# Late expert rows of a mixture of experts: three passes by weighted one-hot products, earlier gathers, all joins on VectorE

## The edit

The last pass of expert 14 is added by one-hot products too, so three passes go that way and nine one-hot tiles are built, transposed and copied instead of six. Five of its six products stand ahead of the last expert's second pass, and its rows are scaled ahead of the last expert's first multiply. The gathers wait for the writes up to expert 13 and for the gate and up products of expert 14. VectorE does the joins of all three token tiles, ahead of the second pass's multiply where the last expert has two passes; GpSimd's additions and one weighing are gone. The one-hot halves are compared over 64 columns and broadcast in the addition. Loads of the gate rows start after the gate and up products of expert 13.

```diff
@@ -401,7 +403,7 @@
             load_down(2, 2)
             for e in range(SETS, NE):
                 reload(e % SETS, e)
-            sp.wait_ge(S("downed"), 14 * PASSES + 1)
+            sp.wait_ge(S("gated"), turn(0, PREV))
             sp.dma_start(g2rows.rearrange("p a b -> p (a b)"),
                          modd[5].rearrange("s d -> (s d)").partition_broadcast(P)).then_inc(S("g2_in"), 16)
             for h in range(2):
@@ -771,12 +772,13 @@
             last.then_inc(S("first_sorted"), 1)
             gate_up(0, 0, 1)
             pe.wait_ge(S("onehots_done"), 1)
-            for i in range(2 * NT):
-                last = tr(bank[1 + 2 * (i // 4)][:, (i % 4) * P:(i % 4) * P + P], onehots[:, i // NT, i % NT, :],
-                          ident[:, :])
+            for i in range(3 * NT):
+                last = tr(bank[(1, 3, 7)[i // 4]][:, (i % 4) * P:(i % 4) * P + P],
+                          onehots[:, i // NT, i % NT, :], ident[:, :])
             last.then_inc(S("late_ready"), 1)
             sorted_columns(0)
             transposes(0)
+            pe.wait_ge(S("late_copied"), 3)
             for t in range(1, 6):
                 sorted_columns(t)
             pe.wait_ge(S("int_done"), 1)
@@ -792,16 +794,25 @@
                     if j < 2:
                         down(j, i + 1, turn(PASSES, e), turn(PASSES - 1, e))
                     transposes(turn(0, e + 1))
+
+            def late_part(part, t, h):
+                half = slice(HALF * h, HALF * h + HALF)
+                return mm(late_bank(t)[:, h, :], late_T[half, part, t, :], late_y[half, part, min(t, 1), :],
+                          start=(part == 0), stop=(part == 2))
+
+            for t, h in ((0, 0), (0, 1), (1, 0), (1, 1), (2, 1)):
+                pe.wait_ge(S("held_scaled"), min(t, 1) + 1)
+                late_part(0, t, h)
             expert_rest(0, LAST, 5)
             down(0, 6, turn(PASSES, LAST), turn(PASSES - 1, LAST))
-            pe.wait_ge(S("late_copied"), 2)
+            late_part(0, 2, 0)
             for t in range(NT):
-                for part, ready in ((0, "held_scaled"), (1, "last_scaled")):
-                    pe.wait_ge(S(ready), min(t, 1) + 1)
-                    for h in range(2):
-                        half = slice(HALF * h, HALF * h + HALF)
-                        last = mm(late_bank(t)[:, h, :], late_T[half, part, t, :],
-                                  late_y[half, part, min(t, 1), :], start=(part == 0), stop=(part == 1))
+                pe.wait_ge(S("held_scaled"), min(t, 1) + 3)
+                for h in range(2):
+                    late_part(1, t, h)
+                pe.wait_ge(S("last_scaled"), min(t, 1) + 1)
+                for h in range(2):
+                    last = late_part(2, t, h)
                 last.then_inc(S("late_added"), 1)
@@ -1000,9 +1011,9 @@
             A(warm[:, 0:1], epsc[:, :], ACT.Silu)
 
             act.wait_ge(S("late_ready"), 1)
-            for i in range(2):
-                n = 4 - 2 * i
-                A(late_T.rearrange("p a t c -> p (a t c)")[:, 512 * i:512 * i + n * P], bank[1 + 2 * i][:, 0:n * P],
+            for i in range(3):
+                n = (4, 4, 1)[i]
+                A(late_T.rearrange("p a t c -> p (a t c)")[:, 512 * i:512 * i + n * P], bank[(1, 3, 7)[i]][:, 0:n * P],
                   ACT.Copy).then_inc(S("late_copied"), 1)
 
             def gate(at):
@@ -1071,29 +1082,29 @@
                     expert_rest(i * 2 + y, y)
                     gate(turn(0, i * 2 + y + 1))
                     last_pass(i * 2 + y, y)
-            expert_rest(NE - 2, 0)
-            last_pass(NE - 2, 0)
+            expert_rest(PREV, 0)
+            act.wait_ge(S("downed"), turn(PASSES, PREV) + 1)
+            A(ystage[:, 0, :], bank[4][:, :], ACT.Copy).then_inc(S("evacuated"), 1)
             gate(turn(0, LAST))
 
-            def weigh(t, k):
+            def weigh(t):
                 act.wait_ge(S(f"picked_in{t}"), 32)
-                A(picked[:, t, k, :], picked[:, t, k, :], ACT.Copy,
-                  scale=wts[:, 3 * k + t:3 * k + t + 1]).then_inc(S("weighed"), 1)
+                A(picked[:, t, 0, :], picked[:, t, 0, :], ACT.Copy, scale=wts[:, t:t + 1]).then_inc(S("weighed"), 1)
...
@@ -1555,29 +1559,33 @@
             dve.sem_inc(S("turned"), 1)
             dve.wait_ge(S("first_sorted"), 1)
             cp(xs[:, :, :], bank[2][:, :].rearrange("p (k j) -> p k j", k=KD)).then_inc(S("x_staged"), 1)
-            pos, start, from_held = g1.rearrange(flat)[:, 0:6], r2[:, 1, LAST:LAST + 1], r2[:, 0, 0:1]
-            held_w, last_w, held_at = (g.rearrange(flat)[:, 0:6] for g in (g2, g3, g4))
-            last_at = sel[:, 2, 0:6]
-            v(stt(from_held, start, -float(HALF), off[:, LAST:LAST + 1], ALU.add, ALU.max))
-            d(ts(held_at, pos, from_held, None, ALU.subtract))
-            v(ts(held_w, pos, from_held, None, ALU.is_ge))
-            d(ts(last_w, pos, start, None, ALU.is_ge))
-            v(stt(mk[:, 0, 0:6], held_w, float(PAIRS), pos, ALU.mult, ALU.max))
+            pos, off_last = g1.rearrange(flat)[:, 0:6], off[:, LAST:LAST + 1]
+            start_prev, start_last, from_held = r2[:, 1, PREV:PREV + 1], r2[:, 1, LAST:LAST + 1], r2[:, 0, 0:1]
+            marks, held = r1.rearrange(flat), sig.rearrange(flat)
+            late = marks[:, 36:42]
+            v(stt(from_held, start_last, -float(HALF), off_last, ALU.add, ALU.max))
+            for i, bound in ((18, start_prev), (24, off_last), (30, from_held), (12, start_last)):
+                d(ts(marks[:, i:i + 6], pos, bound, None, ALU.is_ge))
+            d.settle()
+            d(tt(marks[:, 0:6], marks[:, 18:24], marks[:, 24:30], ALU.subtract))
+            v(tt(marks[:, 6:12], marks[:, 30:36], marks[:, 12:18], ALU.subtract))
+            v(tt(late, marks[:, 0:6], marks[:, 30:36], ALU.add))
+            d(tt(held[:, 0:18].rearrange("p (a b) -> p a b", a=3), marks[:, 0:18].rearrange("p (a b) -> p a b", a=3),
+                 wts[:, 0:6].unsqueeze(1).broadcast_to([P, 3, 6]), ALU.mult))
+            d(stt(mk[:, 0, 0:6], late, float(PAIRS), pos, ALU.mult, ALU.max))
+            for part, bound in enumerate((start_prev, from_held, start_last)):
+                d(ts(held[:, 18 + 6 * part:24 + 6 * part], pos, bound, None, ALU.subtract))
+            v(tt(marks[:, 18:24], late, wts[:, 0:6], ALU.mult))
             d(cp(src_u[:, 0:6], mk[:, 0, 0:6]))
-            d(tt(held_w, held_w, wts[:, 0:6], ALU.mult))
-            v(tt(last_w, last_w, wts[:, 0:6], ALU.mult))
-            d(ts(last_at, pos, start, None, ALU.subtract))
-            d(tt(wts[:, 0:6], wts[:, 0:6], held_w, ALU.subtract))
-            v(tt(held_w, held_w, last_w, ALU.subtract))
-            dve.wait_ge(S("count_done"), 1)
-            counts = count_row.unsqueeze(1).broadcast_to([P, 2, HALF])
-            for part, at, weight in ((0, held_at, held_w), (1, last_at, last_w)):
+            v(tt(wts[:, 0:6], wts[:, 0:6], marks[:, 18:24], ALU.subtract))
+            dve.wait_ge(S("tri_done"), 3)
+            for part in range(3):
                 for t in range(NT):
-                    o = onehots[:, part, t, :].rearrange("p (h j) -> p h j", h=2)
-                    second = tri[:, :].rearrange("p (h j) -> p h j", h=2)
-                    d(ts(o, counts, at[:, t:t + 1], weight[:, t:t + 1], ALU.is_equal, ALU.mult))
-                    v(ts(second, counts, at[:, 3 + t:4 + t], weight[:, 3 + t:4 + t], ALU.is_equal, ALU.mult))
-                    v(tt(o, o, second, ALU.add))
+                    one, two, n = tri[:, 0:HALF], tri[:, HALF:P], 6 * part + t
+                    d(ts(one, count_row, held[:, 18 + n:19 + n], held[:, n:n + 1], ALU.is_equal, ALU.mult))
+                    v(ts(two, count_row, held[:, 21 + n:22 + n], held[:, n + 3:n + 4], ALU.is_equal, ALU.mult))
+                    one, two = (x.unsqueeze(1).broadcast_to([P, 2, HALF]) for x in (one, two))
+                    v(tt(onehots[:, part, t, :].rearrange("p (h j) -> p h j", h=2), one, two, ALU.add))
             dve.sem_inc(S("onehots_done"), 1)
             multiply(0)
             for t in range(6):
@@ -1585,12 +1593,21 @@
             dve.wait_ge(S("hs_copied_a"), 6)
             dve.wait_ge(S("hs_copied_v"), 6)
             dve.wait_ge(S("pad_done"), 1)
-            with dve.Fori(0, NE - 1) as e:
+            def to_next(e):
                 expert_rest(e)
                 nxt = dve.value_load(off_i[0:1, bass.ds(e + 1, 1)], min_val=0, max_val=PAIRS)
                 stage_x(nxt)
                 turn_over(turn(PASSES, e))
+
+            with dve.Fori(0, PREV) as e:
+                to_next(e)
                 multiply(turn(0, e + 1))
+            to_next(PREV)
+            dve.wait_ge(S("g2_in"), 48)
+            dve.wait_ge(S("evacuated"), turn(PASSES, PREV) + 1)
+            for g in range(2):
+                tt(late_y[:, 0, g, :], ystage[:, 0, :], g2halves[:, g, :], ALU.mult).then_inc(S("held_scaled"), 1)
+            multiply(turn(0, LAST))
 
```

(97 more changed lines are left out.)

## The computation

```python
def _moe(h, router_w, router_b, w_gate, w_up, w_down):
    ...                          # top-1 group of experts, top-2 experts in it, weights w
    gates = jnp.sum(jax.nn.one_hot(expert, N_EXPERTS, dtype=jnp.float32) * w[..., None], axis=1)
    hg = jnp.einsum('td,edf->tef', h, w_gate)
    hu = jnp.einsum('td,edf->tef', h, w_up)
    act = jax.nn.silu(hg) * hu * gates[..., None].astype(h.dtype)
    return jnp.einsum('tef,efd->td', act, w_down)

    # in the layer, and behind it
    x = x + gate2 * moe_out.reshape(x.shape)
    y_prompt = _rmsnorm(xp, final_norm_w)
```

## The kernel as it stood

| What | Value |
|---|---|
| Median of three runs (lowest, highest) | 588.38 us (586.31, 592.21) |
| Profiled execution, its span | 588.75 us, 587.0 us |
| PE, VectorE, ScalarE, GpSimd busy | 493.6, 226.4, 146.5, 111.9 us |
| DMA over the span | 281 GB/s |
| Write of the last rows of expert 14 issued; first gather | 543.37 us; 551.39 us |
| A token tile's join on VectorE, three steps | 1.28 + 1.22 + 1.22 us |
| One weighing of 1024 columns on ScalarE | 1.15 us |
| 12 late products (24 instructions) behind the last down product | 5.42 us from 573.06 us |

### Profiler output for the unedited kernel

How to read it: one execution, slowest core, us unless ns; L and a number is a source line. 1 busy time by engine, 2 the same in 40 slices (tenths; PEclk the granted TensorE clock), 3 DMA queues, 4 the chain that set the end, 5 groups by cost and what they waited for, 6 DMA issues and landing times. The chain is left out here.

```text
span 587.0 us, 8130 instructions
## 1 busy us (share of the span) xinstructions
PE 493.6 (84%) x2958; PEld 248.4 (42%) x2959; DVE 226.4 (39%) x542; ACT 146.5 (25%) x281; POOL 111.9 (19%) x185
## 2 busy tenths in 40 slices
PE   1869889999869999969978998888797798777864
PEld 1225579664669544558522332233232232222221
DVE  2689964999941203753611010110000000000086
ACT  3546862720238300330201000110000000001042
POOL 2000511988930124105000000000000000000341
PEclk9998989999979999975989999899998899888988
DMA  8990140838498960207999967389999999999732
GB/s 291 351 393 10 45 154 2 294 136 308 149 383 316 380 250 0 108 2 292 419 421 418 421 251 306 159 319 412 427 420 425 419 424 424 423 428 414 223 125 108
DMA packets 38147, 165.10 MB, mean 281 GB/s; under 512 B 2760, under 2 KB 3528, under 8 KB 32352
## 3 DMA queue, kind: packets, MB, share of 16 engines
q1 hardware_dynamic: 31408, 146.32, 63.2%
q10 hardware_dynamic: 4288, 10.33, 4.6%
q0 software_dynamic: 2416, 7.98, 3.8%
HBM read 153.28 MB, written 11.34 MB: 280 GB/s over the span
## 5 line engine op out<-in xcount | busy, mean ns | idle before, releaser
L706 PE MATMUL psum<-arena 128*64 128x512 f32 x672 | 158.5, 627 | 22.4 <-DVE arena L1510 10.6
L706 PEld LDWEIGHTS psum<-arena 128*64 128x64 f32 x672 | 52.0, 144 | 117.5 <-issue 105.8
L719 PE MATMUL psum<-arena 128*64 128x512 f32 x336 | 80.7, 623 | 18.0 <-ACTq L1038 14.3
L1515 DVE TENSOR_TENSOR arena<-arena,psum 128x256 f32<-128x256 f32 x21 | 8.8, 420 | 188.3 <-ACT arena L1011 188.3
L1765 POOL DMA_INDIRECT arena<-sorted_outputs,src_u x6 | 5.8, 961 | 279.9 <-DMA sorted_outputs<-arena 278.4
L719 PEld LDWEIGHTS psum<-arena 128*64 128x64 f32 x336 | 26.3, 144 | 65.9 <-issue 65.9
L1011 ACT ACTIVATE arena<-psum 128x256 f32<-128x256 f32 x21 | 8.0, 383 | 151.9 <-PE psum L706 130.2
L635 PE MATMUL psum<-arena 128*128 128x512 f32 x96 | 41.5, 592 | 0.0
L635 PEld LDWEIGHTS psum<-arena 128*128 128x128 f32 x96 | 18.2, 190 | 22.3 <-issue 22.0
L505 PE MATMUL psum<-arena 128*128 128x388 f32 x64 | 24.1, 527 | 0.8 <-ACT arena L874 0.8
L463 PE MATMUL psum<-arena 128*2 128x512 f32 x64 | 17.3, 690 | 8.4 <-DMA arena<-in_w_mod 8.4
(11 more groups left out here) (315 smaller groups left out, 647.8 us busy)
## 6 DMA issues: line engine op xcount, KB each, us to landing
arena<-in_w_gate SPq DMA_DIRECT2D x16, 2048.0 KB, 16.6
arena<-in_w_up SPq DMA_DIRECT2D x16, 2048.0 KB, 21.6
arena<-in_w_down SPq DMA_DIRECT2D x16, 2048.0 KB, 20.8
arena<-in_w_mod SPq DMA_DIRECT2D x12, 2048.0 KB, 14.9
arena<-in_w_in SPq DMA_DIRECT2D x3, 2048.0 KB, 18.5
sorted_outputs<-arena ACTq DMA_DIRECT2D x38, 128.0 KB, 7.1
arena<-in_w_out SPq DMA_DIRECT2D x2, 2048.0 KB, 13.7
arena<-modulation_rows ACTq DMA_DIRECT2D x3, 1024.0 KB, 10.3
```

The lines of the kernel that those rows point to most:

```text
L706: last = mm(bank[0][HALF * t:HALF * t + HALF, :], xs[:, k, :], gu[:, :, k, t * 256:t * 256 + 256], start=(k == 0), stop=(k == KD - 1))
L719: last = mm(bank[4][HALF * h:HALF * h + HALF, :], hiddenT[:, s * P + t * HALF:s * P + t * HALF + HALF], dn[:, 2 * t + s, h * 512:h * 512 + ...
```

## On the chip

Slower: a run takes 1.1% more time than it did.

The changed kernel takes 593.74 us (median of 26 runs) against 586.79 us of the kernel before (26 runs). The ratio is 1.0114, 95% interval 1.0084 to 1.0143: slower by about 6.7 us. Executions fall into a faster and a slower state; every ratio here compares executions in the faster one alone, while the times are medians of all. The profiled execution has a span of 590.3 us against 587.0.

What follows compares the result with a forecast made beforehand. The prediction took the last down product to be held back by VectorE at the end. A tail gain of about 3 us against a start loss of 1.6 (-3.1 + 1.6 = -1.5 us) gave 586.8 us, between 583.8 and 590.

Steps and rivals of the forecast that it cites:

- The gathers should start near 543: Kernel's end: gathers feeding the joins, without the wait for expert 14's write, start near 543 instead of 551.39, landing before 552.7.
- Three joins, then the last down product near 566, 2 us earlier: Kernel's end: three VectorE joins of about 3.75 us run to 564; multiply, transposes and copy put the product near 566.
- About 3.6 us instead of 5.20: Last down product's duration: its idle time shrinks to short pieces, so it runs faster, gaining another 1.5 us.
- The other five fit into a gap: Kernel's end: five of the late products fit into a gap; only one more stands behind the last down product.
- One more late product of 0.43 us: Kernel's end: one more late product stands behind the last down product and adds 0.43 us.
- The loop starts about 1.6 us later: Kernel's start: nine one-hot tiles, three more transposes and one more copy delay the loop 1.6 us, reaching the end nearly whole.
- The way to the other side: Kernel's end: gathers and gate-row load collide with last weight loads; joins end 3 us later, PE's clock falls: about 590 us.

## Review

### Why the prediction was wrong

The prediction said 586.8 us, a gain of 1.5 us; the change costs about 6.7 us (ratio 1.0114, interval 1.0084 to 1.0143). The main cause is that the gathers did not start earlier. Three joins in a row, released as late as before, now stand ahead of the last expert's second multiply, and the transposes, the copy and the last down product wait behind them. The end of the kernel, counted from ScalarE's SiLU in the last expert's first pass, grew from 37.15 to 43.76 us. Releasing the gathers ahead of that SiLU, and nothing else, brought it to 36.84 us and the time to 588.49 us (ratio 1.0044, 1.0002 to 1.0086). What remains fits the longer start, where nine one-hot tiles are built instead of six.

- **"The gathers should start near 543": the step that failed.** It reckoned with the write of expert 13's rows as the last thing that the gathers wait for. They also wait for a count that ScalarE gives, where the last expert has two passes or fewer, in a branch behind the SiLU of its first pass. The first gather started 1.54 us behind that SiLU before the change and 1.52 us behind it after. The trace of the kernel before named the write of expert 14's rows as the releaser; the write and ScalarE's count came nearly together, and the change took away only the one. The changed kernel's trace names ScalarE's line, and so does that of the kernel before with nine one-hot tiles, whose end is the old one: its first gather started 1.52 us behind the SiLU.
- **"Three joins, then the last down product near 566, 2 us earlier".** It started 4.8 us later, counted from the SiLU (22.89 instead of 18.08 us). Before, the multiply ran ahead of the second join, the transposes beside it, and only a copy stood behind it. Now a third join of 3.7 us and the chain of multiply, transposes and copy (from 567.47 to the down product's start at 569.43) stand behind one another. Moving the joins alone into the kernel before made its end 6.1 us longer (ratio 1.0108, 1.001 to 1.0206).
- **"About 3.6 us instead of 5.20" for that product.** It took 6.18 us. The joins left PE idle for 3.10 us ahead of the transposes and 0.80 behind them, and the mean granted clock in the product was 0.59; before, PE idled 0.89 and 3.70 us there, and the clock was 0.70. With the gathers released early PE idled 0.80 us ahead of the product, the clock was 1.00 and it took 3.65 us. The weight loads in it followed each other every 0.43 us there and, for most of the product, every 0.85 us in the changed kernel, the upper and the lower of the clock's two levels. So the mechanism held where its condition, early gathers, was given; in the changed kernel it was not. Why the clock stayed low for longer than before, after no more idle time, is open.
- **"The other five fit into a gap".** The five late products took 4.54 us (mean granted clock 0.62, behind 3.36 us of idle PE) and delayed the last expert's second pass. Before them, VectorE held its first multiply for 2.43 us, for the gate rows, which let it start scaling only at 547.80 though their loads were issued from 521.22 on. The second pass started 7.78 us behind the SiLU, not 2.53. The joins hid this, but it was a second hold: with the joins put back alone the time stayed at 593.4 us (ratio 1.012, 1.0042 to 1.0198), where 2.03 us of the delay was a VectorE addition that met one of GpSimd's. With the five products and the scaling moved as well the time came to 591.66 us (1.0057, 1.0014 to 1.01), with the last down product at 18.09 us as before.
- **"One more late product of 0.43 us".** The products behind the last down product took 6.27 us instead of 5.42, twice that term; at granted clock 1.00 in both, so the clock is not why.
- **"The loop starts about 1.6 us later": right as far as the runs go.** Against the profile that it was worked out from it was 2.26 us (21.91 instead of 19.65): a one-hot tile took 0.90 us and not 0.82, while the transposes and the copy cost the 0.7 us reckoned (11.52 instead of 10.81 us from the first transpose to the second expert). A second profile with six tiles shows 20.61 us, and against that it was 1.3. That this delay reaches the end is not shown by itself. Nine tiles alone in the kernel before gave a ratio of 1.006 (1.0016 to 1.0104), but with an end that was longer too. The 1.0044 (1.0002 to 1.0086) that remained with early gathers, about 2.6 us, fits it.
- **The way to the other side** named late rows and joins that end 3 us later. The joins did end late, but through ScalarE's order: the gathers themselves landed as fast as before (median 5.7 us, before 5.8). The gate rows did land late, as it said: their 256 KB loads, issued earlier and beside the last weight loads, took a median 25.0 us to landing instead of 13.2, and VectorE waited for them. The gathers landed late only where they were early: 8.4 us, so the first join began 5.1 us behind the SiLU. Even with the forecast's early gathers the end was only 0.3 us shorter than before the change, not 3 us.

### What to carry to other kernels

A wait for several counts shows only the one that came last. Before reckoning with an earlier start, list every count the engine waits for, and where in the program order of the other engine each is given. A count that another engine gives behind a wait of its own moves only when it is moved itself. Work moved onto an engine ahead of a step of the critical chain delays that chain unless the work's own inputs come earlier too: two more joins of 3.7 us ahead of the multiply moved the last down product 4.8 us back here, and 0.4 us where their gathers came early. Look for a second hold close behind the first before undoing one part.

### What the runs showed of the hardware

VectorE and GpSimd held each other up. An addition of two SBUF operands over 1024 columns took VectorE 1.22 us alone. In the changed kernel with the joins put back it took 3.25 us when GpSimd's addition had started 0.79 us ahead of it (2.95 us from 568.50); VectorE's then ended 1.09 us behind GpSimd's end. In the kernel before, where VectorE's addition started first (566.22 against 566.29), it kept 1.23 us and GpSimd's took 3.37 us, where its next two steps took 2.68. By the Trainium skill, "SBUF — State Buffer", section "SBUF: two separate sides", the port pair that GpSimd and a VectorE instruction with two SBUF inputs share is an exclusive lock that whoever starts first holds for the whole instruction. These rows agree. So the end of the kernel before is not fixed, with the two starts 0.07 us apart: with nine one-hot tiles built at the start, GpSimd's addition came first, and the unchanged end took 39.87 us instead of 37.15.
